# Attention with probabilities turned one slot behind their scores and values three behind, in place of two and four

## What was changed

The transposes of a slot, and their copies by VectorE and ScalarE, move from two slots behind the scores to one; the products with the values move from four slots behind to three, and with them the slots in which the last copies of outputs stand. Number and size of the operations stay as they are, and so do all buffers.

```diff
 # TensorE
             def slot(u, p, j, prev):
                 if j < NJ:
                     scores(u, p, j)
-                x = back(u, j, 2, prev)
+                x = back(u, j, 1, prev)
                 if x and x[1] < NJ:
                     turn(*x)
-                x = back(u, j, 4, prev)
+                x = back(u, j, 3, prev)
                 if x and x[1] % 2 == 0:
                     values(x[0], x[1] // 2)
...
-                for j in range(NJ, NJ + 3):
+                for j in range(NJ, NJ + 2):
                     slot(u, None, j, True)
 # VectorE
                 if j < NJ:
                     maxima(u, j)
-                x = back(u, j, 2, prev)
+                x = back(u, j, 1, prev)
                 if x and x[1] < NJ:
                     probs_copied(v, *x, 4)
-                if j % NJ == 3 and (prev or j > NJ):
+                if j % NJ == 2 and (prev or j > NJ):
                     inverse(u - 1 if j < NJ else u, 1 - p)
                     outputs(v, u - 1 if j < NJ else u, 1)
...
-                for j in range(NJ, NJ + 4):
+                for j in range(NJ, NJ + 3):
                     slot(u, 0, j, True)
 # ScalarE
-                x = back(u, j, 2, prev)
+                x = back(u, j, 1, prev)
                 if x and x[1] < NJ:
                     probs_copied(act, *x, 5)
                 if j < NJ:
                     exps(u, p, j, prev)
-                if j == 11:
+                if j == 10:
                     outputs(act, u, 0)
...
-                for j in range(NJ, NJ + 2):
+                for j in range(NJ, NJ + 1):
                     slot(u, None, j, True)
```

## What the kernel has to compute

```python
for blk in range(S // Q_BLOCK):                       # Q_BLOCK = 128
    q0, q1 = blk * Q_BLOCK, (blk + 1) * Q_BLOCK
    s = (einsum(q_nope[:, q0:q1], k_nope[:, :q1])
         + einsum(q_rope[:, q0:q1], k_rope[:, :q1])) * scale
    s = where(k_chunk <= q_chunk, s, -inf)
    prob = softmax(s, axis=-1)
    outs.append(einsum('bhqk,bkhd->bqhd', prob, v[:, :q1]))
```

## The kernel as it stood

| | us |
|---|---|
| median of 3 runs | 2445.57 |
| lowest, highest | 2444.41, 2451.78 |
| the profiled execution's own time | 2446.4 |
| its span in the trace | 2444.7 |
| TensorE matmul busy over the span | 2107.0 (86%) |
| scores, matmuls of L626 | 154.9 |
| turns, matmuls of L636 | 85.9 |
| maxima, VectorE L717 | 97.0 |
| exponentials, ScalarE L753 | 94.6 |

### One profiled run, no edit

How to read it: one execution, slowest core, us unless ns; L and a number is a source line. 1 busy time by engine, 2 the same in 40 slices (tenths; PEclk the granted TensorE clock), 3 DMA queues, 4 the chain that set the end, 5 groups by cost and what they waited for, 6 DMA issues and landing times. The chain is left out here.

```text
span 2444.7 us, 30532 instructions
## 1 busy us (share of the span) xinstructions
PE 2107.0 (86%) x11411; PEld 1287.0 (53%) x11411; DVE 743.6 (30%) x1383; ACT 601.4 (25%) x1332; POOL 473.9 (19%) x543
## 2 busy tenths in 40 slices
PE   7999996999979999499799968999985987888871
PEld 4555554666644444387688866666653322322220
DVE  1111113655512212343211015577652121111105
ACT  2222223555502112333212014233220211111111
POOL 1122220000011110000000017766621111011003
PEclk9999997999989999799899958999996999899995
DMA  6131127122011110255342141222145999999995
GB/s 236 44 86 43 50 62 258 27 52 53 1 59 48 37 56 26 39 86 108 83 116 82 48 159 66 75 76 81 62 168 223 384 424 425 424 422 421 418 388 222
DMA packets 97370, 374.98 MB, mean 153 GB/s; under 512 B 16933, under 2 KB 33386, under 8 KB 70378
## 3 DMA queue, kind: packets, MB, share of 16 engines
q1 hardware_dynamic: 76330, 314.67, 35.6%
q0 software_dynamic: 19776, 54.55, 6.4%
q10 hardware_dynamic: 1152, 4.19, 0.4%
HBM read 323.04 MB, written 67.11 MB: 160 GB/s over the span
## 5 line engine op out<-in xcount | busy, mean ns | idle before, releaser
L2251 PE MATMUL ps<-w_gu,rows_t 128*64 128x512 f32 x1024 | 261.8, 670 | 64.0 <-DMA w_gu<-w_up 62.3
L2251 PEld LDWEIGHTS ps<-w_gu,rows_t 128*64 128x64 f32 x1024 | 79.3, 153 | 223.4 <-issue 157.0
L391 PE MATMUL ps<-w_u,x_t 128*128 128x512 f32 (+2 forms) x512 | 185.6, 524 | 4.3 <-DVE x_t L461 4.3
L626 PE MATMUL ps<-k_s,q_s 96*128 96x512 f32 (+3 forms) x384 | 154.9, 515 | 18.3 <-issue 18.3
L391 PEld LDWEIGHTS ps<-w_u,x_t 128*128 128x128 f32 x512 | 98.2, 192 | 90.1 <-issue 62.6
L1097 PE MATMUL ps<-tk_lo,h_hi 128*128 128x512 f32 x320 | 125.4, 392 | 8.9 <-DVE ba_lo L1087 8.9
L1730 PE MATMUL ps<-w_o,mix_t 128*128 128x512 f32 x256 | 128.2, 628 | 1.6 <-ACT mix_t L1777 1.6
L1097 PE MATMUL ps<-tk_hi,h_lo 128*128 128x512 f32 x320 | 125.1, 391 | 0.0
L1097 PE MATMUL ps<-tk_hi,h_hi 128*128 128x512 f32 x320 | 125.0, 391 | 0.0
L885 PE MATMUL ps<-w_o,o_t 128*128 128x512 f32 x256 | 113.4, 601 | 8.0 <-DVE o_t L950 8.0
L2269 PE MATMUL ps<-w_d,act_tt 128*64 128x512 f32 x512 | 116.9, 598 | 0.5 <-issue 0.5
(11 more groups left out here) (382 smaller groups left out, 3499.0 us busy)
## 6 DMA issues: line engine op xcount, KB each, us to landing
w_gu<-w_gate SPq DMA_DIRECT2D x64, 1024.0 KB, 21.9
w_gu<-w_up SPq DMA_DIRECT2D x64, 1024.0 KB, 24.8
w_d<-w_down SPq DMA_DIRECT2D x64, 1024.0 KB, 19.1
w_tk<-w_in SPq DMA_DIRECT2D x5, 2048.0 KB, 11.6
proj_d<-tok_o POOLq DMA_DIRECT2D x40, 256.0 KB, 2.3
tk_in<-proj_d SPq DMA_DIRECT2D x8, 1280.0 KB, 6.0
yf<-y_d SPq DMA_DIRECT2D x4, 2048.0 KB, 14.2
q_d<-q_feat POOLq DMA_DIRECT2D x8, 768.0 KB, 6.6
```

The lines of the kernel that those rows point to most:

```text
L391: mm = pe.matmul(b[:, 0:cn], x_t[p][:, k, :], w_u[:, k, c0:c0 + cn], start=(k == 0), stop=(k == KD - 1))
L626: mm = pe.matmul(ps[:, b, 0:cn], q_s[p][:, a, i * P:(i + 1) * P], k_s[p][:, a, g * BANK:g * BANK + cn], start=True, stop=True)
L2251: mm = pe.matmul(ps[half, 2, :].rearrange("p (g n) -> p g n", g=2), rows_t[:, k, half], w_gu[q][:, h, :, k, :], start=(k == 0), stop=(k == ...
```

## Timing with the edit

Slower: a run takes 1.6% more time than it did.

| | before | after |
|---|---|---|
| median, us | 2445.14 | 2485.05 |
| lowest, highest, us | 2444.41, 2451.78 | 2482.84, 2486.90 |
| span in the trace, us | 2444.7 | 2483.7 |
| TensorE matmul busy, us | 2107.0 | 2119.6 |

The changed kernel takes 1.0157 times the time of the kernel before (95% interval 1.0137 to 1.0176), 39.9 us more by the medians.

A forecast was written before the change was run, and what follows sets the result against it. TensorE was taken to set the attention's pace; waits added less waits removed gave about 3 us a pair, 24 over eight, less 1 for the tail: 2445.6 + 23, about 2468 us, 8 times in 10 between 2449 and 2490.

The forecast's parts named there:

- the one that was named: Attention, every second slot: one slot behind, about 1.3 us covers a latency of about 1.7; TensorE waits 0.4 to 0.6.
- Two other causes: Attention, rivals in the experiments: values' new lag does the damage; ScalarE's copy before each exponential closes a one-slot ring; no chances.
- a pair before at about 34 us: Attention before the change: a pair of heads takes about 34 us, with TensorE setting the pace and waiting little.
- Seven waits a pair for exposed exponentials: Attention, where no values are multiplied between scores and turn: seven waits a pair at 0.55 us, 3.9 us.
- shortened the cover: Four-block slot: preceding turn and next scores, 0.49 and 1.13 us, less some 0.3 for overlapping records, cover about 1.3.
- One wait more at a pair's start: Pair's start: ScalarE copies the last turn before the first short exponential, covered by one short score group; 1 us more.
- Waits given back: Attention: waits for VectorE's copies and exponentials go, 10.4 + 5.0 = 15.4 us, or 1.9 us a pair.
- The tail, 1 us less: Attention's end: a shorter tail takes 1 us off the 24 us lost over eight pairs.
- nothing that absorbs the delay: Stages behind the attention: they start later by as much as the attention loses; nothing there absorbs it.
- The other side: Attention: order shifts to cover the latency, only old waits vanish, 15 us less, about 2430 us; chance of faster 0.12.

## Looking back

### Why the direction was right and the size too small

The forecast was slower, 2468 us with a range of 2449 to 2490; the kernel took 2485.05 us, against 2445.14 before. The cause is the one that was named, but its cost was put at 23 us and is 40.

**The main cause.** In every second slot of the attention the turn of the probabilities now comes before the exponentials that it needs, and TensorE, which sets the pace, sits idle. The matmuls of the turns had 11.7 us of idle time before them and now have 38.5, of which 38.4 end with ScalarE's exponentials. A pair of heads takes 40.53 us in place of 35.96. Moving the turns alone cost 31 us (2477.18 us); putting a group of products with the values between the scores and the turn gave 23.5 of the 39.9 us back (2461.56 us); and lengthening the way from scores to exponentials by 0.38 us lengthened six of the eight waits of a pair by 0.38 to 0.45 us. Two other causes fall. The values, though they lose 74 us when they alone move closer (2519.97 us), wait for copies for only 0.8 us in all in the changed kernel. And with ScalarE's exponentials put ahead of its copies in the first eight slots the waits in the slots with two, three and four key blocks stayed as they were (0.76, 0.68 and 0.59 us). The forecast put a pair before at about 34 us; it is 35.96, but no term of its sum used that.

**Seven waits a pair for exposed exponentials, 0.55 us each, 3.9 us: the mis-sized term.** The forecast priced each place where a turn stands too close behind its scores at the idle time alone. Seven waits are there, between 0.33 and 0.76 us, and their idle time is 3.84 us a pair, so the idle time was forecast well. But an idle gap costs more than its length. Without a wait, the record of a turn begins 0.16 us before that of the preceding scores ends; behind a wait that overlap is lost, and the turn's own record is some 0.05 us longer (0.66 against 0.60 us for four blocks). Each of the eight waits therefore costs 0.21 us more than it shows, 1.7 us a pair and 13 us in the kernel. The forecast counted such overlaps when it shortened the cover, and not when it priced the restart; the seven waits cost about 5.3 us a pair and not 3.9. The Trainium skill, "TensorE: Matmul & The Clock Gate", section "Step-by-step: what each phase is for", says that the drain of one matmul overlaps the fill of the next in a back-to-back stream, and that a lone matmul pays for its drain. The 0.16 us of overlap here, and its absence behind each wait, agree with it, with the reserve that ends of matmuls are modelled in the trace.

**One wait more at a pair's start, as ScalarE copies the last turn before the first short exponential, 1 us.** The size was right: 0.89 us idle, 1.1 us with the restart. Its cause was told too simply. With ScalarE's exponentials put ahead of its copy the turn waited 0.32 us for VectorE's copy and the following values 0.31 us for ScalarE's, so that the pair's start gained only 0.23 us. As later values waited for copies, the kernel as a whole gained nothing (2486.95 us).

**Waits given back, 1.9 us a pair.** The forecast took all 10.4 us of waits for VectorE's copies and all 5.0 us of waits for exponentials off the time. The total is near what came, 1.7 us, but in part by luck. The wait for VectorE's copy at the pair's end was real time, 1.3 us idle and about 1.4 with its restart, and it went, together with 0.3 us of overlap that two groups right behind it had lacked. But most of the 5.0 us of waits for exponentials stood before weight loads, which ran under matmuls: before the matmuls themselves only one such wait stood in the whole attention, of 1.2 us. This is its line in the wait list of the kernel before:

```profile
PE ps L636 <- ACT prob L753: 1.2, 1, 1.2
```

That part gave back next to nothing; the lost overlap behind the copy's wait, which the forecast had not counted, made up for most of it.

**The sum, redone.** Per pair 3.84 + 0.89 us of idle time, 1.7 us of restarts, less some 1.7 us given back: 4.7 us, against 4.57 measured; times eight and less the 1.7 us of the tail, 36 us, against 35.4 measured over the attention. Another 2.3 us came right behind it, where the granted clock over the first 40 us was 0.75 in place of 0.83. That is not a fixed part of such a change: with the turns moved alone the stretch had a clock of 0.83 and took 49.7 us (49.4 before), and in the changed kernel with exponentials ahead of copies it had 0.83 and took 49.1. Why the clock differs there from kernel to kernel is open. The attention's start, 0.5 us later, and the later stages, 0.8 us, complete the 39.0 us between the two traces; the medians are 39.9 us apart.

**The tail, 1 us less, and nothing that absorbs the delay.** From the last scores to the last product with the values it takes 7.4 us in place of 9.1, so the tail gave 1.7 us. That nothing absorbs the delay holds: all stages behind the attention start later by 36 to 39 us.

**The other side, 2430 us by cover that sorts itself out.** It did not come. Even with the values placed so that nearly every slot of a pair's middle was covered, the kernel took 2461.56 us, as a pair's end then lay open: the turn of its last slot waited 1.56 us for exponentials that ScalarE made only after copying the turn before.

### What to carry to other kernels

When work is moved closer to what it needs, list for every slot the latency of the other engines and the work that lies between on the bound engine, the short slots and the seams between iterations above all; two slots of cover that look idle may be just enough (0.38 us more of latency cost the kernel before 2.3 us in a pair of 36). Price a gap on TensorE as its idle time and the overlap that is lost at its end, and count a wait only where it holds back a matmul and not a weight load that runs under one. Two lags that are moved together should be costed together: here each half alone had its own loss, 31 and 74 us, and the two together had 40.

### What the runs showed of the hardware

Two more memsets a slot, ahead of each row maximum, made VectorE's list longer, and in some slots VectorE then stood still for 5.84 to 7.25 us with nothing to wait for, two such stops in the trace of either kernel with the edit and none in those without it. The instruction queue's row of the page with the edit and of the kernel before shows more code fetched, 45 packets and 33:

```profile
q14 instruction: 45, 0.37, 0.0%
```

```profile
q14 instruction: 33, 0.27, 0.0%
```

VectorE's list for the attention has a loop of three rounds over two pairs each, which jumps back twice, and the two stops lie where the second and the third round begin: 82 us apart in one kernel, 94 us in the other, two pairs in each. That the loop's body had to be fetched again in each round is the likely reading; no run isolates it. The Trainium skill, "Runtime: NRT & Kernel Launch", section "Instruction fetch mechanics", says that a taken branch whose target isn't in the window of two pages stops the engine until the page is fetched. The packets and the stops agree with it.

In the changed kernel with that edit, a stop of VectorE went with a stretch of low clock on TensorE, which was busy for 3.89 of ten microseconds there. The windows below give, behind their bounds and their length, the busy time of TensorE, its weight loads, VectorE, ScalarE and GpSimd, then the granted clock, the DMA share and GB/s: the clock is 0.68 in the ten microseconds that hold most of the stop, part of which ran at the lower level (1.2 GHz; 1.00 stands for 2.4 GHz), and 0.98 again in the ten behind them.

```profile
520.00:530.00 10.00, 3.89 (x35) 3.50 (x36) 2.07 (x10) 1.51 (x5) 0.00 (x0) 0.68 0.41 99
530.00:540.00 10.00, 8.02 (x49) 4.39 (x45) 5.53 (x24) 3.56 (x11) 0.00 (x0) 0.98 0.01 2
```

The waits of the changed kernel itself, all under 1 us in the middle of the attention, left the clock at 1.00 from 420 to 660 us.
